# Output product's last quarter split one block sooner, and constant products while x loads

**Profiler page.** How to read it: one execution, slowest core, us unless ns; L and a number is a source line. 1 busy time by engine, 2 the same in 40 slices (tenths; PEclk the granted TensorE clock), 3 DMA queues, 4 the chain that set the end, 5 groups by cost and what they waited for, 6 DMA issues and landing times.

```text
span 2009.1 us, 25417 instructions
## 1 busy us (share of the span) xinstructions
PE 1976.2 (98%) x9918; PEld 1608.7 (80%) x9918; DVE 1039.6 (52%) x1458; ACT 713.0 (35%) x1058; POOL 18.8 (1%) x57
## 2 busy tenths in 40 slices
PE   8999999999999999999999999999999999999998
PEld 6988788888888777778888887767778998888887
DVE  5354565435465455475534556665445585533544
ACT  5342442212243444443212243444433452213232
POOL 0000000000000000000000000000000000000000
PEclk9999999999999999999999999999999999999999
DMA  4421423233233221233233324122323323233322
GB/s 151 97 63 50 116 66 104 87 111 96 81 89 125 101 83 53 78 91 99 84 105 104 87 81 138 57 64 59 102 76 96 114 64 104 76 106 91 104 67 81
DMA packets 299983, 180.79 MB, mean 90 GB/s; under 512 B 19179, under 2 KB 295764, under 8 KB 299900
## 3 DMA queue, kind: packets, MB, share of 16 engines
q1 hardware_dynamic: 288959, 178.90, 30.6%
q10 hardware_dynamic: 10941, 0.75, 0.4%
HBM read 175.80 MB, written 2.75 MB: 89 GB/s over the span
## 4 chain that ended last, share of the span: by engine, by line
PE 91%; DVE 4%; ACT 3%; issue 1%; DMA 1%; SPq 0%; DVEq 0%; ACTq 0%
PE psum L1726 28%; PE psum L1728 27%; PE psum L1727 27%; PE psum L1982 1%; PE psum L1935 1%; DVE wl L1094 1%; PE psum L1944 1%; PE psum L1907 1%; PE psum L1957 1%; PE psum L2019 1%; PE psum L1993 1%; ACT wh L613 1%; PE psum L1874 1%; DMA stage<-in_ffn_w_up_dram 1%; PE psum L2001 1%
## 5 line engine op out<-in xcount | busy, mean ns | idle before, releaser
L1094 DVE TENSOR_TENSOR wl<-stage,wh 128x2048 fp32r<-128x2048 f32 (+2 forms) x170 | 353.0, 2076 | 124.9 <-ACT wh L613 118.3
L613 ACT CAST wh<-stage 128x2048 fp32r<-128x2048 f32 (+2 forms) x164 | 283.3, 1727 | 229.5 <-PE psum L1728 221.4
L1726 PE MATMUL psum<-xl,wh 128*128 128x512 f32 (+1 forms) x768 | 305.7, 398 | 2.7 <-DVE work L1176 1.5
L1726 PE MATMUL psum<-x2l,wh 128*128 128x512 f32 x768 | 302.8, 394 | 1.6 <-DVE wl L1094 1.2
L1728 PE MATMUL psum<-x2h,wh 128*128 128x512 f32 x768 | 299.1, 389 | 0.0
L1727 PE MATMUL psum<-x2h,wl 128*128 128x512 f32 x768 | 299.0, 389 | 0.0
L1728 PE MATMUL psum<-xh,wh 128*128 128x512 f32 (+1 forms) x768 | 293.6, 382 | 0.0
L1727 PE MATMUL psum<-xh,wl 128*128 128x512 f32 (+1 forms) x768 | 293.0, 382 | 0.0
L1726 PE MATMUL psum<-hidl,wh 128*128 128x512 f32 x528 | 205.7, 390 | 2.6 <-DVE wl L1094 2.6
L1728 PE MATMUL psum<-hidh,wh 128*128 128x512 f32 x528 | 205.4, 389 | 0.0
L1727 PE MATMUL psum<-hidh,wl 128*128 128x512 f32 x528 | 205.4, 389 | 0.0
(11 more groups left out here) (342 smaller groups left out, 2621.3 us busy)
## 6 DMA issues: line engine op xcount, KB each, us to landing
stage<-in_ffn_w_gate_dram SPq DMA_DIRECT2D x44, 512.0 KB, 4.0
stage<-in_ffn_w_up_dram SPq DMA_DIRECT2D x44, 512.0 KB, 5.3
stage<-in_w_in_dram SPq DMA_DIRECT2D x40, 512.0 KB, 4.1
stage<-in_ffn_w_down_dram SPq DMA_DIRECT2D x32, 384.0 KB, 3.9
stage<-in_a_w_in_dram SPq DMA_DIRECT2D x22, 512.0 KB, 4.7
stage<-in_w_gate_dram SPq DMA_DIRECT2D x22, 512.0 KB, 4.1
stage<-in_w_up_dram SPq DMA_DIRECT2D x22, 512.0 KB, 5.3
stage<-in_ffn_w_down_dram SPq DMA_DIRECT2D x32, 320.0 KB, 3.5
```

Source lines behind the costliest of these rows:

```text
L613: nc.scalar.copy(wh[:, par, 0:n], stage[:, par, 0:n]).then_inc(w_hi, 1)
L1094: vec.tensor_tensor(wl[:, par, 0:n], stage[:, par, 0:n], wh[:, par, 0:n].bitcast(F32), ALU.subtract).then_inc(w_lo, 1)
L1726: mm(out, a_hi, b_lo, start=start, stop=False)
```

**Old kernel.**

| what | value |
|---|---|
| median of three executions | 2011.59 us |
| the profiled execution's own time | 2010.86 us |
| its span | 2009.1 us |
| PE (matmul) busy | 1976.2 us, 98% |
| VectorE busy | 1039.6 us, 52% |
| ScalarE busy | 713.0 us, 35% |
| PE's share of the chain that ended last | 91% |

**Task.**

```python
def first_block(x, ...):                       # D_MODEL 1024, SEQ 512, float32
    h = h + mlstm_mixer(rmsnorm(h, g), ...)    # ends in hs @ w_out        (1024 x 1024)
    h = h + swiglu(rmsnorm(h, g), ...)         # (silu(h @ w_gate) * (h @ w_up)) @ w_down
    kv = rmsnorm(h, kv_norm_g) @ w_kv
    h = h + chunked_relpos_attention(...)      # ends in out @ w_o         (1024 x 1024)
    h = h + swiglu(rmsnorm(h, g), ...)
    return rmsnorm(h, final_norm_g)
def second_block(x, ...):
    x = x + rmsnorm(merged @ w_out)            # merged: two gated attention branches
    x = x + rmsnorm(swiglu(rmsnorm(x), ...))
```

**Modification.** Both streams of the first two mixers get a flag with which the last blocks are split one block sooner: with the flag, the step that split outA's last block also splits outB's block 0, and the step that split outB's block 0 splits outB's block 1. The call in `out_and_up` goes, on both engines. ScalarE's wait in `split_half` is for one block fewer. And TensorE multiplies the constant `ones` by itself, in a bank that is not yet in use: 4, 2, 2 and 2 times ahead of the transposes of the four row blocks of x, and 5 times behind them.

```diff
-    def __init__(self, st, names, rate):
+    def __init__(self, st, names, rate, own=False):
+        self.own = own
...
         last = self.first + len(self.blocks)
-        return [b + 2 for b in ([self.first - 1] if step == -1 else self.ended[step] if step < len(self.ended) else [])
-                if b + 2 <= last]
+        ended = [self.first - 1] if step == -1 else self.ended[step] if step < len(self.ended) else []
+        found = [b + 2 for b in ended if b + 2 <= last]
+        if self.own:
+            found = [c for b in found for c in ({last - 1: [b, last], last: [last + 1]}.get(b, [b]))]
+        return found
...
-        a_stream = Stream(st, a_names, A_RATE)
+        a_stream = Stream(st, a_names, A_RATE, True)
...
-                               "B_outA"], B_RATE)
+                               "B_outA"], B_RATE, True)
...
-                act.wait_ge(mm_done, st[name].b0 - 1)
+                act.wait_ge(mm_done, st[name].b0 - 2)
                 nc.scalar.copy(out_hi[name][:, j, :], stage[:, j, 0:1024]).then_inc(w_hi, 1)
...
-                split_half(name, 1)
                 split_up(0)
...
                 o, u = st[name], st[up]
-                split_half(name, 1)
                 split(u.b0, 0, SLOT)
...
+            def run_ahead(n):
+
+                for _ in range(n):
+                    mm(psum[:, 1, 0:P], ones[:, :], ones[:, :], start=True, stop=True)
...
             for t in range(TT):
+                run_ahead((4, 2, 2, 2)[t])
                 pe.wait_ge(x_in[t], 16)
...
             tile_turn(5)
+            run_ahead(5)
```

**Predicted.** TensorE was taken to bound the kernel; 4.9 us at the first outB, 1.7 at the second and 2.3 at the start sum to 8.9, less 0.6 for new small waits, giving 2003.3 us, range 2001.0 to 2006.8.

**After the run.** Change in run time: -0.42%.

The whole change takes 2001.89 us (median of 6 executions, 2001.68 to 2002.66) against 2011.06 us for the kernel before on the same chip: 9.2 us less, a ratio of 0.9958 with a 95% interval of 0.9948 to 0.9969. The profiled execution took 2001.68 us, its span 2000.0 us.

The account below looks back on a forecast made before the run.

Parts of the forecast that it names:

- First outB: At the first output product, earlier splits remove TensorE's 3.30 us wait and 1.4 us of slow matmuls with restart; 4.9 us.
- Second outB: At the second outB, waits of 0.44 and 1.18 us fall on a chain starting sooner; 1.7 us with restarts.
- Small new waits: 0.6 us taken off the gain, such as for the second feed-forward block's low part, delivered just in time by VectorE.
- The start: First projection: constant products fill holes between transposes, bringing full clock before 12.7 instead of about 17.3; 2.3 us.
- The other side: Products don't raise the clock, cost about 0.43 us each; early splits delay attentions' last steps; 2014 us; slower, chance 0.02.

**Why the forecast time was right and one of its terms was not.**

**The time.** Forecast were 2003.3 us with a range of 2001.0 to 2006.8; measured were 2001.89 us, 9.2 us less than the kernel before (ratio 0.9958, 0.9948 to 0.9969), where 8.3 were forecast.

**The main cause is the earlier split of the weights of outB, the last quarter of the output product.** With that half of the change alone, and no constant product, the kernel took 2002.23 us in the median of 7 executions on one chip and of 7 on another, against 2010.43 and 2009.67 for the kernel before: 8.2 and 7.4 us by the medians, 7.1 and 6.7 by the means (95% intervals of the ratios 0.9957 to 0.998 on both). The stretch from outB's first matmul to the sum of squares in the feed-forward behind it fell from 29.41 to 25.11 us at the first output product and from 26.65 to 25.10 at the second, by 4.3 and 1.55 us.

**First outB: right in its mechanism and nearly in its size.** The forecast was 4.9 us, for a wait of 3.30 us and slow matmuls behind it, because the addition queued on VectorE behind a low part whose weights came late. Its parts, 3.30 us of wait and 1.4 us of slow matmuls with the restart, add up to 4.7 us and not to 4.9, so the whole sum was 0.2 us too high. The addition moved from 238.88 to 232.09 us, the wait and the slow matmuls went, and 4.3 us came off; the other 0.4 us are a new wait of 0.31 us and its restart, for which the forecast had a term of its own. One detail came out otherwise: the load and the cast moved ahead of TensorE's first quarter, as forecast, but the low part didn't (229.89 us, with the first quarter from 228.55 to 231.43). The addition was still 0.66 us behind its quarter, which TensorE's second quarter covered. That the order on VectorE held TensorE was shown by changing that order alone in the kernel before: the third quarter did not wait, the stretch fell from 29.41 to 26.47 us, and the kernel took 2006.69 us. That the late load counts too was shown by the same run: 1.45 us of wait stayed, for the low part of the feed-forward's second block, whose cast had waited 1.01 us for its DMA, and only the earlier split brought 25.11. The Trainium skill's page "Trainium Architecture — The Big Picture", section "Inside one NeuronCore", says that each engine has an instruction stream of its own and that they meet only at semaphores; the trace agrees, as the addition's quarter had ended at 234.22 us (233.83 + 0.39) while VectorE had it 4.7 us further back in its stream.

**What was missed there is that 4.3 us is no constant.** In three traces of kernels with the splits and VectorE's order as before the same stretch took 29.07, 29.41 and 31.19 us, as the load behind the wait took 5.3 to 6.4 us from issue to cast and none, 6 or 10 matmuls followed at the lower clock. With the early splits it took 25.11 us in all four traces. The mean of the three, 29.9, less 25.1 is 4.8, and with 1.5 at the second outB 6.3 us: most of the 6.7 to 7.1 us in the means, and more than the forecast of 6.0 (4.9 + 1.7 - 0.6).

**Second outB: right in its size, not in its cause.** Forecast were 1.7 us less small new waits, for the same order on VectorE as at the first; 1.55 came off, with a new wait of 0.30. But there the order alone is worth only 0.1 us: with the addition first the wait of 0.44 us for it went, the stretch was 26.55 us instead of 26.65, and TensorE waited 1.75 us instead of 1.18 for the second block's low part. What brought the 1.55 us is the earlier split; whether by the earlier load or by the work that it takes off both engines there was not tested apart.

**Small new waits: right.** 0.6 us were taken off in the forecast for them; 0.31 and 0.30 us appeared, and 0.1 us of restart behind each, both for the low part of the feed-forward's second block, as named.

**The start: wrong.** The step that failed is the term of 2.3 us for the constant products: that TensorE is at its lower clock until about 17.3 us and that the products would end this. It was taken from one execution as if every one began so. The trace with the whole change has the start 2.8 us earlier, which seems to bear it out. But a profiled execution of the splits alone, with no constant product at all, also began its first projection with matmuls of 0.39 us and had the gains at 30.14 us, as early as the 30.09 of the whole change on the same chip. (TensorE transposes the norm gains right behind the projections' first block, so their time marks its end.) Another had 9 slow matmuls and the gains at 32.24. So a slow start costs 2.1 us, close to the 2.3 forecast, but the kernel without the products pays it in some executions and not in others. Side by side the products moved the mean from 2003.17 to 2002.42 us, 0.75 us, not clear of noise with 7 and 5 executions, and the median not at all (2002.23 and 2002.39); added alone to the kernel before they gave 2009.51 us, ratio 0.9998 (0.9989 to 1.0008). What the times show more clearly is that they narrow: 2001.68 to 2002.72 in 11 executions with them, 2002.04 to 2005.56 in 14 without. The Trainium skill's page "TensorE: Matmul & The Clock Gate", Part 1, states that the activity monitor doesn't restart with a kernel, so that the same kernel sees different numbers of slow matmuls at its start. By that page a term read from one start is one draw; the traces here agree, with 0, 7, 9, 9 and 10 slow matmuls in the starts without the products behind the transposes.

**Why the sum still held.** The start was forecast 1.5 us too high (2.3 against 0.75 in the mean), the two output products 0.7 to 1.1 us too low (6.0 against 6.7 to 7.1 in the means); 0.4 to 0.8 us of what the splits win is not assigned to a place. Part of it can lie in the last stretch of the kernel, from the last total of squares on, which took 10.5 to 11.0 us in six traces and 11.95 and 12.15 us in two, both with the splits as before, where the clock was at its lower level for twice as long. The errors cancel in part, which was luck: the means of the parts come to 7.5 to 7.9 us against 8.3 forecast, and the whole change won 9.2 us by the medians in the first measurement and 7.3 (2009.67 to 2002.39) in a second on another chip. The kernel before ranges over 4 us by itself (2007.83 to 2011.84), and its median moved from 2011.06 to 2009.67 us between these two measurements, that of the whole change only from 2001.89 to 2002.39.

**The other side.** The products were feared to cost 0.43 us each ahead of the transposes. They didn't: the first projection began at 12.43, 12.57 and 12.63 us in the three traces with all of them and at 12.49, 12.49, 12.51 and 12.74 us in the four without any; they run in the holes that the loads of x leave. It was also feared that the early splits hold up the attentions' last steps. They don't: from the transposed gains to outB's first matmul TensorE took 198.59 us before and 198.60 after, and from the first total of squares to the second outB 585.74 and 585.76.

**What to carry to other kernels.**

When an engine waits for a short operation of another, look at what stands ahead of that operation in the other's stream, and then at what that one in turn waits for: here a 1.2 us addition stood behind a subtraction that waited for a cast that waited for a DMA whose buffer was freed one block too late. Mending the order alone gave 3.3 us in the mean, freeing the buffer earlier gave 7. A term read from a stretch behind idle time (the start, a restart of TensorE's clock) should be read from several executions, and given by its mean; warming products at a start can be worth more for the spread of the times than for their median.

**What the runs showed of the hardware that was not expected.**

TensorE's clock came to full pace through transposes alone in one execution (first projection's matmul 0.39 us long, nothing but transposes before it), and had not in three others with the same stream up to there, whose first matmuls took 0.63 us. Nearly equal idle times ended differently: behind 3.27 us no matmul was slow, behind 3.30 us six were, behind 4.28 us ten; behind 3.56 to 3.58 us at the start of the third mixer, with 0.8 to 0.9 us more shortly after, 12 to 27 were, all of them shorter ones (256 columns). And with four products ahead of the transposes the clock was up by 9.18 us and again at half from 12.40 to 15.20 us, behind a gap of only 1.64 us. What decides it beyond the length of the idle time was not tested.
